# Dilated attention taken in steps of both heads, with scores on alternating row halves and the dense projections in one piece

## The chip, the cores and the metric

The kernel runs on all 8 cores of one Trainium2 chip. Each core computes two of the 16 sequences, by itself. The metric is the device time of the slowest core in microseconds, given as the median of several runs.

## What is computed

The layer takes `x` of 16 sequences x 2048 tokens x 1024 channels. Its first half is cut here to what matters:

```
proj = x @ w_in                      # q, k, v of 24 heads x 64, a Fourier input, two gates
for g, (window, dilation) in enumerate(((128, 1), (512, 4), (2048, 16))):   # 8 heads each
    # a query sees the keys at distance m*dilation, |m| <= 64
    p = exp(q @ k.T / 8 + bias);  out_g = p @ v / sum(p);  lse_g = log(sum(p))
attn  = softmax over g of lse_g, applied to out_g      # = (sum of p@v over g) / (sum of p over g)
y     = gate_a * (attn @ w_attn_out) + gate_f * (real 2-D DFT of the Fourier input @ w_fourier_out)
h     = layernorm(alpha * x + y @ w_out)
out   = layernorm(alpha * h + squared-relu MLP(h))
```

The softmax over the three dilations makes one quotient of the three unnormalised sums, so a pair of heads needs one accumulator over all three dilations and one division at the end.

## The kernel before

Every engine has its own program (TensorE, ScalarE, VectorE, GpSimd, and SP for DMA), with the order of the work written out by hand and counted semaphores between them (`Ev.tick`, `Ev.at`). Each engine takes its instructions in that order. For each of the two sequences the stages are: load and transpose `x`, with the values of group 0 and the first q and k; attention; Fourier branch; gates and merge; output projection, layer norm and MLP. The change is in attention, in the Fourier branch's loads, and at the end of the load stage.

Attention runs over 12 pairs k = (pp, g), with `PAIRS` in the order pp = 0..3, and in each g = 0, 1, 2 (dilations d = 1, 4, 16). A pair is two heads, e2 = 0 and 1, whose q and k lie on partitions 0 to 63 and 64 to 127 of the tile `qk`. Its tokens make 16 key chunks (visits), each with a query window of up to 256 columns (128 for d = 16).

An item is one head and one score bank: two visits for d = 1 and 4 (448 or 512 columns, 16 items in a pair), four visits for d = 16 (512 columns, 8 items). An item goes through four engines:

- TensorE `scores` (L333): 64 rows of q and k into a score bank (three in turn)
- ScalarE: exp from the bank into `PT` (L623; three buffers in turn)
- VectorE: `PT` times a table of exp(bias) (L817)
- TensorE `values` (L350): V with a column of ones, times `PT`, into output banks of 512 query positions of one head (three in turn); VectorE `add_out` copies them into `acc` for g = 0 (L771) and adds them for g = 1 and 2 (L782), 8 of these in a pair

TensorE's order within a pair is: scores of two items ahead; then for each item the scores two further on, a share of the dense work, the values of the item before. The dense work is the q and k projections of pair k + 1 (8 tiles of 8 matmuls with 512 columns, L291) and for k = 0 and 1 also the 16 value tiles of the next group (L279). It is cut into equal numbers of matmuls per item (`dense_rate`: 12, 4 or 8), and ScalarE moves a finished tile to `qk` or `V` (L568, L570). Dense tiles use two banks. Pair k + 1 starts when ScalarE has moved the last of its eight tiles.

After the third pair of a head pair pp, its denominators (row 64 of `acc`) are turned over (`denominators`, SP's queue): `acc` row to DRAM (`den_s`), back as 128 x 32 (`rd`), reciprocal on VectorE (L786), to DRAM (`rden_s`), and back as a broadcast over 64 partitions (`rbc`, 1 MB in one DMA). VectorE then makes eight products `attnT = acc * rbc` of 512 columns (L795). In the order of VectorE the reciprocal of pp - 1 stands behind the sixth item of the pair g = 0 of pp, and the products behind items 10 to 13 of it. For pp = 3 all this lies in the Fourier branch.

GpSimd's queue holds the weight loads `load_wqk`, which convert to bf16 and wait for the last projection of pair k - 2 before they refill its buffer, and, in the first sequence, between them `cast_weight`, which makes bf16 copies of the MLP's weights in DRAM.

In the Fourier branch TensorE multiplies by four DFT tiles of 1 MB (`dftb`), two buffers; the second two are loaded by SP after `denominators(3)`, and wait for TensorE to be done with the first two (L1092). The merge needs the products of pp = 3, and the Fourier result `reft`, whose two Nyquist rows come by DMA.

```
for ii, it in enumerate(its):
    if ii + 2 < len(its):
        scores(*its[ii + 2])
    for _ in range(dense_rate(k)):
        next(dense, None)
    if ii > 0:
        values(*its[ii - 1], (FIRST[k] + ii - 1) % 3)
```

Of the kernel before, what the change touches and what calls it, by code (L numbers as in the profile page):

```python
# [12 lines left out]
S = 2048  # L13
# [45 lines left out]
def visits_of(d):  # L59
# [4 lines left out]
    for c in range(16):  # L64
        seg, kc = c // nkc, c % nkc
        qa, qb = max(0, 128 * kc - 64), min(L, 128 * kc + 192)
        j0 = qa - (128 * kc - 64)
        if d == 16:
            bank_i, bcol = c // 4, 128 * (c % 4)
        else:  # L70
            bank_i, bcol = c // 2, 256 * (c % 2) + j0
        out.append((c, seg * L + qa, qb - qa, bank_i, bcol))
# [3 lines left out]
def emit(table):  # L76
# [65 lines left out]
    PT = at("PT", 192704, BF16, [3, 512])  # L142
    rd = at("rd", 195808, F32, [32])
    rbc = at("rbc", 196448, F32, [2, S], parts=64)
# [9 lines left out]
    dftb = at("dftb", 137248, BF16, [2, 8, 512])  # L154
# [17 lines left out]
    def ev(name):  # L172
# [9 lines left out]
    dft_in = [ev("dft_in%d" % i) for i in range(2)]  # L182
# [7 lines left out]
    den_out, den_in, rden_out, rden_in, nyq_in = (  # L190
        ev(n) for n in ("den_out", "den_in", "rden_out", "rden_in", "nyq_in"))
# [18 lines left out]
    OT = {}  # L210
    for d in VIS:
        for ot in range(4):
            of = [v[3] for v in VIS[d] if v[1] < 512 * (ot + 1) and v[1] + v[2] > 512 * ot]
            OT[d, ot] = (min(of), max(of))
    items = {d: [(e2, bi) for e2 in range(2) for bi in range(VIS[d][-1][3] + 1)] for d in VIS}

    def dense_tiles(k):

        out = [("v", k + 1, c) for c in range(16)] if k < 2 else []
        if k + 1 < 12:  # L220
            out += [("proj", k + 1, which, tq) for which in range(2) for tq in range(4)]
        return out

    def dense_rate(k):
        return (192 if k < 2 else 64 if k < 11 else 0) // len(items[GROUPS[PAIRS[k][1]][1]])

    def dense_done(k, ii):

        rate = dense_rate(k)
        return [t for j, t in enumerate(dense_tiles(k)) if (8 * j + 7) // rate == ii] if rate else []  # L230
# [11 lines left out]
    def tensor_program(pe):  # L242
# [66 lines left out]
        def dense_of(s, k):  # L309
            for n, t in enumerate(dense_tiles(k)):  # L310
                b = 6 + n % 2
                if t[0] == "v":
                    yield from v_tile(s, t[1], t[2], b)
                else:
                    yield from proj_tile(s, t[1], t[2], t[3], b)
# [998 lines left out]
```

## Time and profile before

| | |
|---|---|
| Time, median of 3 runs | 2483.66 us (2480.3 to 2486.26) |
| Profiled execution | 2486.26 us; span of its slowest core (core 2) 2484.6 us |
| Spans of the 8 cores | 2460.1 to 2484.6 us |
| TensorE busy | 2221.4 us (89% of the span) |
| VectorE busy | 1074.1 us (43%) |
| ScalarE busy | 780.7 us (31%) |
| Weight load of one pair (`wqk`), issue to landing | 7.7 us (median) |

The span runs from the first to the last instruction of the core. Busy time counts an engine's instructions; matmuls are pipelined, so a busy TensorE isn't one at its peak. "Granted clock" is the share of TensorE's full clock that it got. A row of waits or of the timeline tells in square brackets how long the engine stood idle and what released it.

### The profile page before, as it was taken

The page shows a single profiled execution, that of the slowest core. Times are in us where ns is not written, and L with a number is a line of the kernel's source. Part 1 is how long each engine was busy: PE and PEld are TensorE (multiplying, and loading weights), DVE is VectorE, ACT ScalarE, POOL GpSimd, SP SyncE. Part 2 cuts the span into 40 slices and gives each one's busy share as a digit, 9 for nine tenths or more (in the row PEclk, how much of TensorE's full clock was granted, in tenths as well). Part 3 has the DMA queues.
Part 4 walks back from the last instruction along what each step waited for, and adds up shares of the span by engine and source line. Part 5 has one row for each costly group of instructions (what it writes and reads, how often), then busy time and mean ns, then how long its engine had stood idle before and what let it go on. Part 6 is the DMA issues. An engine that isn't in the chain of part 4 may idle for free.

```text
span 2484.6 us, 33575 instructions; the slowest of 8 cores (2460.1 to 2484.6 us)
## 1 busy us (share of the span) xinstructions
PE 2221.4 (89%) x11166; PEld 1092.0 (44%) x11378; DVE 1074.1 (43%) x1928; ACT 780.7 (31%) x1434; POOL 171.3 (7%) x202
## 2 busy tenths in 40 slices
PE   2999887879979999999938999997999899999996
PEld 1554333524434444444424554444444344444443
DVE  0223554533454454545132246665344444444442
ACT  0544443312233232323013444542222422223220
POOL 0000000000000020202020000000000001011012
PEclk9999898889989999999969999998999899999998
DMA  9515445354324453535365011215212344544342
GB/s 190 113 26 68 70 69 86 81 127 76 58 85 165 141 178 129 188 122 180 120 142 142 9 18 35 44 27 137 69 26 68 110 153 146 176 140 166 135 155 101
DMA packets 51303, 265.41 MB, mean 107 GB/s; under 512 B 7794, under 2 KB 7922, under 8 KB 30716
## 3 DMA queue, kind: packets, MB, share of 16 engines
q1 hardware_dynamic: 37540, 207.16, 24.6%
q0 software_dynamic: 13600, 56.10, 14.3%
q8 instruction: 100, 1.64, 0.3%
q14 instruction: 63, 0.52, 0.1%
HBM read 302.27 MB, written 35.91 MB: 136 GB/s over the span
## 4 chain that ended last, share of the span: by engine, by line
PE 78%; DMA 13%; DVE 4%; issue 3%; ACT 1%; POOL 1%; SPq 0%; DVEq 0%; POOLq 0%; ACTq 0%
PE bank L520 17%; PE bank L507 17%; PE bank L291 11%; PE bank L441 9%; PE bank L279 7%; PE bank L452 5%; PE bank L462 4%; DMA xs<-x 3%; DMA den_s<-acc 3%; PE bank L333 3%; DMA rbc<-rden_s 2%; PE bank L350 2%; DMA rd<-den_s 1%; DMA rden_s<-rd 1%; PE bank L264 1%
## 5 line engine op out<-in xcount | busy, mean ns | idle before, releaser
L507 PE MATMUL bank<-h1T,wup 128*128 128x512 bf16 x2000 | 447.3, 381 | 14.8 <-ACT ah1T L679 8.6
L520 PE MATMUL bank<-hidT,wdn 128*128 128x512 bf16 x2016 | 446.0, 379 | 2.2 <-DMA wdn<-wdn_s 0.5
L291 PE MATMUL bank<-xT,wqk 128*128 128x512 bf16 x1482 | 377.8, 388 | 6.6 <-issue 4.5
L507 PEld LDWEIGHTS bank<-h1T,wup 128*128 128x128 bf16 x2048 | 200.7, 98 | 251.9 <-issue 19.6
L520 PEld LDWEIGHTS bank<-hidT,wdn 128*128 128x128 bf16 x2048 | 200.3, 98 | 241.1 <-issue 1.0
L703 ACT ACTIVATE hidT<-rr 128x512 bf16<-128x512 f32 x256 | 161.2, 630 | 359.8 <-DVE rr L955 359.0
L955 DVE TENSOR_SCALAR rr<-bank,pvec 128x512 f32<-128x512 f32 x256 | 189.6, 749 | 178.9 <-PE bank L507 174.3
L441 PE MATMUL bank<-xT,wg 128*128 128x512 bf16 x1000 | 230.5, 380 | 1.5 <-issue 0.3
L623 ACT ACTIVATE PT<-bank 128x448 bf16<-128x448 f32 (+1 forms) x320 | 177.6, 568 | 127.3 <-PE bank L350 102.9
L817 DVE TENSOR_TENSOR PT<-PT,tab 128x448 bf16<-128x448 bf16 (+1 forms) x320 | 129.3, 407 | 181.4 <-ACT PT L623 178.7
L291 PEld LDWEIGHTS bank<-xT,wqk 128*128 128x128 bf16 x1536 | 133.1, 99 | 164.9 <-issue 44.0
L279 PE MATMUL bank<-wv,xT 128*128 128x512 bf16 x744 | 181.9, 389 | 8.6 <-DMA xs<-x 7.0
L967 DVE SCALAR_TENSOR_TENSOR ah1T<-bank,pvec,ah1T 128x512 f32<-128x512 f32 x64 | 48.1, 751 | 313.1 <-PE bank L520 313.1
L875 DVE TENSOR_TENSOR t<-bank,gts 128x512 f32<-128x512 f32 x128 | 88.6, 692 | 197.2 <-PE bank L452 191.6
L782 DVE TENSOR_TENSOR acc<-bank,acc 65x512 f32<-65x512 f32 x128 | 135.5, 1067 | 73.2 <-PE bank L350 70.3
L350 PE MATMUL bank<-PT,V 128*65 128x192 bf16 (+3 forms) x864 | 120.8, 249 | 42.9 <-DVE PT L817 42.2
L664 ACT ACTIVATE gts<-bank 128x512 bf16<-128x512 f32 x128 | 76.2, 597 | 254.9 <-PE bank L441 254.9
L441 PEld LDWEIGHTS bank<-xT,wg 128*128 128x128 bf16 x1024 | 100.4, 98 | 121.7 <-issue 2.4
L350 PEld LDWEIGHTS bank<-PT,V 128*65 128x65 bf16 x864 | 85.0, 117 | 114.3 <-issue 58.7
L333 PE MATMUL bank<-qk 64*128 64x256 bf16 (+2 forms) x768 | 114.8, 254 | 15.9 <-ACT qk L568 12.2
L279 PEld LDWEIGHTS bank<-wv,xT 128*128 128x128 bf16 x768 | 88.5, 121 | 79.6 <-issue 21.3
L462 PE MATMUL bank<-wout,mergedT 128*128 128x512 bf16 x494 | 113.8, 383 | 5.1 <-DVE mergedT L878 4.2
(95 smaller groups left out, 1744.8 us busy)
## 6 DMA issues: line engine op xcount, KB each, us to landing
wup<-wup_s SPq DMA_DIRECT2D x64, 1024.0 KB, 5.9
wdn<-wdn_s SPq DMA_DIRECT2D x64, 1024.0 KB, 4.8
xs<-x SPq DMA_DIRECT2D x32, 512.0 KB, 5.1
xr<-x SPq DMA_DIRECT2D x32, 512.0 KB, 4.2
out<-zn SPq DMA_DIRECT2D x32, 512.0 KB, 6.8
wqk<-wqk POOLq DMA_DIRECT2D x24, 512.0 KB, 7.7
wup_s<-wup POOLq DMA_DIRECT2D x8, 1024.0 KB, 15.0
rbc<-rden_s SPq DMA_DIRECT2D x8, 1024.0 KB, 7.4
```

The costliest lines, as they stand in the source:

```text
L279: ins = pe.matmul(bk[:, :], xT[:, dc, t0:t0 + 127 * d + 1:d], wv[:, g % 2, dc, :], start=dc == 0, stop=dc == 7)
L291: ins = pe.matmul(bk[:, :], wqk[:, k % 2, which, dc, :], xT[:, dc, cs512(tq)], start=dc == 0, stop=dc == 7)
L333: ins = pe.matmul(bk[:, bcol:bcol + w], qk[r, k % 2, 1, c * 128:(c + 1) * 128], qk[r, k % 2, 0, q0:q0 + w], start=n == 0, stop=False, skip ...
L350: ins = pe.matmul(obank[e2, ot][0:65, pos - ot * 512:end - ot * 512], V[:, g, c, hg, :], PT[:, pb, bcol + pos - q0:bcol + end - q0], start ...
L441: ins = pe.matmul(bk[:, :], wg[:, 2 * (dc % 2) + af, kc, :], xT[:, kc, cs512(tq)], start=kc == 0, stop=kc == 7)
L462: ins = pe.matmul(bk[:, :], mergedT[:, dc, tok], wout[:, dc, half * 512:(half + 1) * 512], start=dc == 0, stop=dc == 7)
L507: ins = pe.matmul(bk[:, :], wup[:, n % 2, dc, j * 128:(j + 1) * 128], h1T[:, dc, :], start=dc == 0, stop=dc == 7)
L520: ins = pe.matmul(bk[:, :], wdn[:, n % 2, fc, :], hidT[:, fc, :], start=fc == 0, stop=fc == 31)
L623: act.activation(out=PT[:, n % 3, c0:c1], in_=bank[place[("score",) + key]][:, c0:c1], func=AF.Exp).then_inc(a_exp.sem, a_exp.tick(key))
L703: act.activation(out=hidT[:, fc, :], in_=rr[:, fc % 2, :], func=AF.Square).then_inc(a_sq.sem, a_sq.tick(key))
L782: dve.tensor_tensor(out=av, in0=sv, in1=av, op=ALU.add).then_inc(d_acc.sem, d_acc.tick(key))
L955: dve.tensor_scalar(out=rr[:, fc % 2, :], in0=bank[place[("up",) + key]][:, :], scalar1=pvec[:, BUP + fc:BUP + fc + 1], scalar2=0.0, op0=A ...
```

## The change

- Attention runs in steps instead of items: a step is what were two items, one of each head, so 8 steps in a pair for d = 1 and 4, 4 for d = 16 (`STEPS`).
- TensorE's order in a step n: scores of step n + 1, values of step n, then whole dense tiles (one; two for d = 16; two value tiles more in pairs 0 and 1). The scores alternate between the heads, that is between the two row halves, visit by visit, into two banks. Score banks are four, `PT` two buffers of both heads.
- An output bank holds 256 query positions of both heads instead of 512 of one; two banks in turn. For d = 1 and 4 the tiles are shifted by 64 positions, so that a step ends one tile and begins the next, and a pair has nine tiles (`pieces_of`, `tiles_of`). A tile of d = 4 that crosses a residue class is added in two instructions.
- The dense tiles run two ahead: the first two of pair k + 1 belong to pair k - 1, those of pair 1 to the load stage.
- The reciprocal moves to step 6 (of 0 to 7) of g = 0, the eight products one to each step of g = 1. `rbc` comes in four pieces of a quarter, two buffers.
- All four DFT tiles have buffers and are loaded without a wait, the last two between the two halves of the last denominators.

```diff
+def pieces_of(d, q0, w):
+    lead = 0 if d == 16 else 64
+    out = []
+    pos = q0
+    while pos < q0 + w:
+        t = (pos + lead) // 256
+        end = min(q0 + w, 256 * (t + 1) - lead)
+        out.append((t, pos + lead - 256 * t, pos, end - pos))
+        pos = end
+    return out
+def tiles_of(d, step):
+    if d == 16:
+        return (2 * step, 2 * step + 1)
+    return (7, 8) if step == 7 else (step,)
+def dense_step(k, i):
+    out = [("v", k + 1, c) for c in (2 * i, 2 * i + 1)] if k < 2 else []
+    per = 2 if PAIRS[k][1] == 2 else 1
+    for n in range(i * per, (i + 1) * per):
+        kk, m = (k + 1, n + 2) if n < 6 else (k + 2, n - 6)
+        if kk < 12:
+            out.append(("proj", kk, m // 4, m % 4))
     return out
...
+    STEPS = [(k, i) for k in range(12) for i in range(4 if PAIRS[k][1] == 2 else 8)]
+    LAST_PV = (11, 3, 1)
...
+            def scores(k, i):
+                if i == 0:
+                    pe.wait_ge(a_proj.sem, a_proj.at((s, k, 1, 3 if k > 0 else 2)))
...
+                for e2 in range(2):
+                    key = (s, k, i, e2)
+                    bks.append(take(("score",) + key, (a_exp, key), sturn[0] % 4))
+                    sturn[0] += 1
+                for n, (c, q0, w, _, bcol) in enumerate(vs):
+                    for e2 in range(2):
+                        r = slice(64 * e2, 64 * e2 + 64)
+                        ins = pe.matmul(bks[e2][:, bcol:bcol + w], qk[r, k % 2, 1, c * 128:(c + 1) * 128],
+                                        qk[r, k % 2, 0, q0:q0 + w], start=n == 0, stop=False, skip_group_check=True)
...
+                for part in range(2 if d == 16 else 1):
+                    for e2 in range(2):
+                        if part == 0:
+                            pe.wait_ge(d_mul.sem, d_mul.at((s, k, i, e2)))
+                        for (c, q0, w, _, bcol) in (vs[2 * part:2 * part + 2] if d == 16 else vs):
+                            for t, col, pos, n in pieces_of(d, q0, w):
+                                first = (k, t) not in obank
+                                if first:
+                                    obank[k, t] = take(("o", s, k, t), (d_acc, (s, k, t)), 4 + oturn[0] % 2)
...
+            scores(0, 0)
+            for n, (k, i) in enumerate(STEPS):
+                if n + 1 < len(STEPS):
+                    scores(*STEPS[n + 1])
+                values(k, i, n % 2)
+                for t in dense_step(k, i):
+                    for _ in (v_tile if t[0] == "v" else proj_tile)(s, *t[1:], b=6 + dturn[0] % 2):
+                        pass
...
+            for tq in range(2):
+                for _ in proj_tile(s, 1, 0, tq):
+                    pass
             attention(s)
...  (ScalarE)
+            exps(s, 0)
+            for n, (k, i) in enumerate(STEPS):
+                if n + 1 < len(STEPS):
+                    exps(s, n + 1)
+                for t in dense_step(k, i):
                     (v_out if t[0] == "v" else proj_out)(s, *t[1:])
...  (VectorE)
+            muls(s, 0)
+            for n, (k, i) in enumerate(STEPS):
                 pp, g = PAIRS[k]
+                if n + 1 < len(STEPS):
+                    muls(s, n + 1)
+                if g == 0 and pp > 0 and i == 6:
+                    reciprocals(s, pp - 1)
+                if g == 1 and pp > 0:
+                    product(s, pp - 1, i)
+                for t in tiles_of(GROUPS[g][1], i):
+                    add_out(s, k, t)
...  (SP)
         def load_dft(s, n):
-            if n >= 2:
-                sp.wait_ge(f_mm.sem, f_mm.at((s, "pq"[n % 2], 0, 2 if n % 2 == 0 else 1)))
-            sp.dma_start(out=dftb[:, n % 2], in_=dft_d[n // 2, n % 2]).then_inc(
-                dft_in[n % 2].sem, dft_in[n % 2].tick((s, n), 16))
+            sp.dma_start(out=dftb[n // 2][:, n % 2], in_=dft_d[n // 2, n % 2]).then_inc(
+                dft_in[n].sem, dft_in[n].tick(s, 16))
...
+        def rdenominators(s, pp):
             sp.wait_ge(d_rec.sem, d_rec.at((s, pp)))
             sp.dma_start(out=rden_s.rearrange("o (p j) -> (o p) j", j=32), in_=rd).then_inc(
                 rden_out.sem, rden_out.tick((s, pp), 16))
             sp.wait_ge(rden_out.sem, rden_out.at((s, pp)))
...
+            for q in range(4):
+                if q >= 2:
+                    sp.wait_ge(d_attn.sem, d_attn.at((s, pp, 2 * q - 3)))
+                elif pp > 0:
+                    sp.wait_ge(d_attn.sem, d_attn.at((s, pp - 1, 2 * q + 5)))
+                sp.dma_start(out=rbc[:, q % 2, :], in_=rden_s[:, q * H:(q + 1) * H].to_broadcast([64, H])).then_inc(
+                    rden_in[q % 2].sem, rden_in[q % 2].tick((s, pp, q), 16))
...
             denominators(s, 3)
             load_dft(s, 2)
             load_dft(s, 3)
+            rdenominators(s, 3)
```

## Rows read from the trace of the kernel before

**Rows 1.** The page's chain that ended last, by engine:

```profile
PE 78%; DMA 13%; DVE 4%; issue 3%; ACT 1%; POOL 1%; SPq 0%; DVEq 0%; POOLq 0%; ACTq 0%
```

**Rows 2.** Windows (start:end, length, busy times, granted clock): pairs 0, 1, 2, 4; 10 with 11.

```profile
111.07:163.17 52.10, 51.00 (x262) 25.81 (x269) 11.55 (x24) 22.71 (x40) 0.93 (x2) 1.00 0.23 31
163.17:214.90 51.73, 50.80 (x252) 28.94 (x258) 14.53 (x25) 22.06 (x40) 1.22 (x3) 1.00 0.23 32
214.90:234.09 19.19, 18.49 (x126) 9.93 (x129) 10.32 (x16) 8.79 (x16) 1.12 (x3) 1.00 0.94 109
272.87:296.35 23.48, 22.71 (x126) 10.50 (x129) 14.21 (x26) 12.49 (x24) 1.23 (x3) 1.00 0.46 68
1651.58:1686.83 35.25, 30.38 (x195) 15.69 (x198) 25.35 (x43) 17.05 (x32) 1.08 (x2) 0.89 0.01 1
```

**Rows 3.** Windows, sum of pairs 3, 6 and 9, first sequence:

```profile
sum 116.57, PE 83.06 PEld 36.44 DVE 51.07 ACT 40.06 POOL 3.80; mean PE 27.69 PEld 12.15 DVE 17.02 ACT 13.35 POOL 1.27
```

**Rows 4.** Windows, sum of pairs 3, 6 and 9, second sequence:

```profile
sum 83.62, PE 73.14 PEld 33.86 DVE 52.65 ACT 39.79 POOL 1.71; mean PE 24.38 PEld 11.29 DVE 17.55 ACT 13.26 POOL 0.57
```

**Rows 5.** Timeline of PE (start, length, line): items, and two pair starts.

```profile
111.07 0.79 PE L333 MATMUL bank<-qk 64*128 64x192 bf16 x6 [1.35 <-DVE qk L749]
...
281.49 0.35 PE L350 MATMUL bank<-PT,V 128*65 128x192 bf16 x2
...
1497.75 0.39 PE L333 MATMUL bank<-qk 64*128 64x256 bf16 x2
1498.07 1.04 PE L291 MATMUL bank<-xT,wqk 128*128 128x512 bf16 x4
1498.95 0.39 PE L350 MATMUL bank<-PT,V 128*65 128x256 bf16 x3
1499.26 0.39 PE L333 MATMUL bank<-qk 64*128 64x256 bf16 x2
...
1509.63 0.73 PE L333 MATMUL bank<-qk 64*128 64x192 bf16 x6 [0.53 <-ACT qk L568]
```

**Rows 6.** Timeline of ACT and DVE, pair 4 and pair 3:

```profile
281.75 0.60 ACT L570 ACTIVATE qk<-bank 128x512 bf16<-128x512 f32 x1 [0.72 <-PE bank L291]
282.24 0.54 ACT L623 ACTIVATE PT<-bank 128x448 bf16<-128x448 f32 x1
282.89 0.39 DVE L817 TENSOR_TENSOR PT<-PT,tab 128x448 bf16<-128x448 bf16 x1 [0.97 <-ACT PT L623]
283.41 1.08 DVE L782 TENSOR_TENSOR acc<-bank,acc 65x512 f32<-65x512 f32 x1
...
1496.44 0.69 DVE L771 COPY acc<-bank 65x512 f32<-65x512 f32 x1
1499.98 1.28 DVE L795 TENSOR_TENSOR attnT<-acc,rbc 64x512 bf16<-64x512 f32 x2 [2.85 <-DMA rbc<-rden_s]
```

**Rows 7.** Chain that ended last (start, length, what): pair 9, first sequence.

```profile
394.93 15.33 DMA den_s<-acc
410.32 5.22 DMA rd<-den_s
```

**Rows 8.** The same chain: pair 3, second sequence.

```profile
1484.07 4.02 DMA den_s<-acc
...
1490.95 1.40 DMA rden_s<-rd
1492.41 7.41 DMA rbc<-rden_s
```

**Rows 9.** Timeline of PE and DVE and the chain, Fourier branch of both sequences:

```profile
517.57 3.55 PE L405 MATMUL bank<-dftb,AB 128*128 128x512 bf16 x7 [15.61 <-DMA dftb<-dft]
...
1707.33 6.41 DMA rden_s<-rd
...
1721.26 5.01 DVE L795 TENSOR_TENSOR attnT<-acc,rbc 64x512 bf16<-64x512 f32 x8 [14.01 <-DMA rbc<-rden_s]
...
1723.64 8.20 PE L405 MATMUL bank<-dftb,AB 128*128 128x512 bf16 x23 [8.26 <-DMA dftb<-dft]
...
1743.75 1.72 PE L452 MATMUL bank<-attnT,wao 128*128 128x512 bf16 x4 [2.00 <-DMA reft<-nyq]
```

More of the change, by code:

```diff
@@ L320, in attention @@
                 pp, g = PAIRS[k]
                 d = GROUPS[g][1]
-                vis = VIS[d]
-                its = items[d]
-                obank = {}
-                def scores(e2, bi):
-                    key = (s, k, e2, bi)
-                    bk = take(("score",) + key, (a_exp, key), sturn[0] % 3)
-                    sturn[0] += 1
-                    vs = [v for v in vis if v[3] == bi]
-                    r = slice(64 * e2, 64 * e2 + 64)
-                    for n, (c, q0, w, _, bcol) in enumerate(vs):
-                        ins = pe.matmul(bk[:, bcol:bcol + w], qk[r, k % 2, 1, c * 128:(c + 1) * 128],
-                                        qk[r, k % 2, 0, q0:q0 + w], start=n == 0, stop=False, skip_group_check=True)
-                    ins.then_inc(score.sem, score.tick(key))
@@ L357, in attention @@
[L357 to L359 removed]
+                if i == 0 and k == 0:
                     pe.wait_ge(d_v.sem, d_v.at((s, 0, 15)))
                     pe.wait_ge(a_v.sem, a_v.at((s, 0, 14)))
[L362 removed]
+                elif i == 0 and k < 3:
                     pe.wait_ge(a_v.sem, a_v.at((s, g, 15)))
[L364 to L365 removed]
@@ L366, in attention @@
-                dense = dense_of(s, k)
-                for ii, it in enumerate(its):
-                    if ii + 2 < len(its):
-                        scores(*its[ii + 2])
-                    for _ in range(dense_rate(k)):
-                        next(dense, None)
-                    if ii > 0:
-                        values(*its[ii - 1], (FIRST[k] + ii - 1) % 3)
-                for _ in dense:
-                    pass
-                values(*its[-1], (FIRST[k] + len(its) - 1) % 3)
+                vs = [v for v in VIS[d] if v[3] == i]
@@ L784, in reciprocals @@
+            ins.then_inc(d_acc.sem, d_acc.tick((s, k, t)))
         def reciprocals(s, pp):
@@ L850, in fourier @@
             reciprocals(s, 3)
-            for part in range(4):
-                products(s, 3, part)
+            for n in range(8):
+                product(s, 3, n)
             dve.wait_ge(d_attn.sem, d_attn.at((s, 3, 7)))
```

247 lines of the change are left out of this document (102 added, 145 removed).

## The prediction

> **What bounds the kernel now.** First the chain that ended last: TensorE holds 78% of it, DMA 13% [rows 1]. So nearly all of TensorE's work lies on the path, and some transfers do. Then the windows, one for each pair of attention. The reader is to see that pairs with the same work don't take the same time: the three pairs 3, 6 and 9 (d = 1) take 116.57 us in the first sequence [rows 3] and 83.62 us in the second [rows 4], while a pair of d = 4 takes 23.48 at a granted clock of 1.00 [rows 2]. An item of d = 1 without a wait is 1499.26 - 1497.75 = 1.51 us [rows 5], 16 of them 24.2, so about 200.2 - 6 x 24.2 = 55 us in these pairs are waits. The timeline of VectorE tells which: it stands in front of a product until `rbc` lands [rows 6], and the chain before that is the denominators' way through DRAM [rows 7, 8]. Everything behind the product on VectorE waits too, the next multiplication by the table, so `values`, so TensorE. Elsewhere attention is TensorE's own time: in [rows 5] an item is 0.32 scores, 0.88 dense (four matmuls of 0.216), 0.31 values. 512 columns stream in 0.216, so scores and values each hold about 0.10 us that isn't streaming: the change between 64 and 128 rows, twice an item.
>
> **The steps on TensorE.** Per step, both heads: scores 0.22 if the two halves stream side by side, 0.43 if one after the other as now (bounds; no row has two halves in turn). I take 0.22, since a score matmul names 64 of 128 rows [rows 5] and the two heads write different banks. Two changes of row mode 0.20 instead of four. Values: 1024 columns 0.43 and 0.01 for the split pieces (1024 value matmuls a sequence instead of 864; three pieces in 0.31 in [rows 5] show that a cut is nearly free). Dense 8 x 0.216 = 1.73.
> - d = 1: 0.22 + 0.20 + 0.44 + 1.73 = 2.59, two items now 3.02.
> - pairs 0 and 1, 24 dense matmuls: 6.04 and (448 columns) 5.96.
> - d = 16, 16 dense: 4.32.
> - d = 4: 0.19 + 0.20 + 0.39 + 1.73 = 2.51, but see below.
>
> The Trainium skill (TensorEngine Tiling (Array Packing), Tiling Modes, Key Properties) says that different tiles of the array work independently, and that a change of the mode, not of the tile, drains the engine. The 0.10 us at each change of mode agrees with the second half; no run here shows the first.
>
> **The ring of two output banks.** This wait is new. From its third matmul, `values` of step n writes the bank that tile n - 1 had, so it waits for `add_out` of n - 1; behind it on TensorE stands the step's dense tile. On VectorE that add comes after the multiplications for step n and, in g = 1, after a product. From the start of a TensorE step: ScalarE begins to move the last dense tile at 281.75 - 281.49 = 0.26, the first exp at 0.75 (0.49 later), the second at 1.24, which ends at 1.78; multiplication from 1.89 (0.11 later) [rows 5, 6]. Then mul 0.39, product 0.64, add 1.08, each a little overlapped: the bank is free at about C = 4.0 for d = 4, and at 1.94 + 0.42 + 0.69 = 3.1 for d = 1 [rows 6]. From the release TensorE has 0.23 of values and 1.73 of dense to the next step. So the release falls C - T into the next step, T = (C - T) + 1.96, and T = (C + 1.96)/2: 3.0 for d = 4, 2.53 for d = 1. For d = 1 the 2.59 above stands; for d = 4 the ring sets 3.0, where two items take 23.48/8 = 2.94 now. d = 16 has 3.0 us of VectorE (two mul, two adds) in 4.32: no wait. In pairs 0 and 1 a step is twice the ring: none.
>
> **Sum for attention**, per sequence, against [rows 2]:
> - Start: two tiles more in the load stage 3.45, but the wait of 1.35 for the last move [rows 5] is covered by them: +2.2. The first step waits 2.0 for its own exp and mul, since only the scores of one more step lie between.
> - Pair 0: 8 x 6.04 + 2.0 = 50.3 (now 52.1). Pair 1: 47.7 (51.7). Together -5.8.
> - Pairs 2, 5, 8: 4 x 4.32 = 17.3; 0.8 in the first step, where the last two of nine tiles of d = 4 are added first; 1.0 in the last, where the scores of the next pair wait for the tile just computed to be moved (0.26 + 0.60 and the signal). 19.1 (19.2), -0.3 for three. The other eight waits of this kind at pair starts (0.53 idle in [rows 5]) go.
> - Pairs 4, 7: 24.0 (23.5), +1.0 for two.
> - Pairs 10 and 11: six steps of 3.0, two of VectorE's 2.5, four of its 3.0 = 35, as now (35.25): the two tiles moved out were no bound here.
> - Pairs 3, 6, 9 without waits: 3 x (8 x 2.59 + 0.2) = 62.8.
>
> The first five come to -2.9 a sequence.
>
> **The denominators.** They leave at the start of g = 0, as now. The reciprocal's place is now 6 x 2.59 + 2.3 = 17.8 us on, the first product's 8 x 2.59 + 2.3 = 23. Second sequence: `rd` is back 6.5 us on (1484.07 to about 1490.5), no wait. First sequence, worst: 15.33 + 5.22 = 20.6 [rows 7], a wait of 2.8; but its weight traffic on GpSimd's queue is now released about 5 us earlier, so I take 1 us for all three. After the reciprocal 1.40 [rows 8] and a quarter of `rbc`: between 1.4 (16 KB) and 7.41 (1 MB), by size 2.9: 22.5, in time for 23. Pieces 3 and 4 wait on SP for products 2 and 4, three steps ahead of use; behind them on SP stand only the next denominators, 60 us later. So pairs 3, 6, 9 fall by 116.6 - 63.8 = 52.8 and 83.6 - 62.8 = 20.8. A pair's weights are asked for after the sixth of eight tiles as before and used a pair later, some 20 us against a landing of 7.7: nothing.
>
> **Fourier branch.** TensorE idles 15.61 and 8.26 us for the third DFT tile [rows 9]. It is now issued some 12 us earlier, in both sequences in time or nearly. What is late next is VectorE: reciprocal, `rden_s` (6.41 us, now queued behind 2 MB of DFT tiles, some 3 us later), then four quarters of `rbc`, of which the last two wait for products, then products (5.01 us) and `reft`. By its own steps the last product ends near 1727 instead of 1726.3, but then all 16 `reft` operations run through (9.6 us) and the Nyquist rows land near 1739 instead of 1743.7: -4. In the first sequence `rbc` met the DFT tiles and took 11 us; quarters after them: -10. Bounds: 0 to -24 for both.
>
> **Sum.** 2 x -2.9 - 52.8 - 20.8 - 14 = -93.4. The profiled execution took 2486.3, so 2392.9; it lies 2.6 above the median of the runs, so 2390.
>
> **Rivals.**
> - *The halves don't overlap.* 0.2 us more in 24 steps of d = 1, 16 of pairs 0 and 1, 12 of d = 16; the ring hides it in d = 4. 10.7 a sequence: 2411. For it: every score row so far streams one column a cycle. Against: rows and banks differ.
> - *The ring is longer than read*, C by 1 us (adds of two short runs slower than 1.08, a later exp): T rises by 0.44 in 24 steps, 0.5 in 24, 0.2 in 12, 25 a sequence: 2440. For it: only one step of look-ahead, two banks. Against: every duration is in [rows 6]. The Trainium skill (TensorEngine Tiling (Array Packing), Performance Considerations, PSUM Bottleneck) says that tiling speeds up TensorE but not what empties the banks; the 3.0 us of d = 4 is that rule at work in one kind of pair, this rival in two.
> - *The denominators are still late*, so that the move does half of what it says: half of 55 us stays, 2418. For it: 7 to 15 us for 16 KB in the first sequence shows that the queue, not the size, sets them. Against: the place moved from 8 to 17.8 us.
> - *Slower: each change of the row half is paid like a change of mode.* Place: 3 changes in each of 64 steps, 7 in 16, 608 in all. Price: 0.10 each by the switch in [rows 5] up to 0.27, with the rest of the matmul's flight (0.39 long at a pace of 0.216) uncovered. At 0.27 it adds 164 to 2411, of which the ring and pair 11 hide 28: 2547. It decides from 0.16 each. Against: the 0.10 belongs to a change of 64 to 128 rows.
>
> **Numbers.** Forecast 0.55; no overlap 0.18; longer ring 0.13; denominators late 0.08; price per half 0.06. All but the last are faster; of that 0.04 slower, 0.01 same, and one in a hundred to same for what I don't see: faster 0.93, same 0.02, slower 0.05 (0.2%, about 5 us, is what a measurement can tell). The low end: the ring absent in d = 4 (-16) and the full 24 in the Fourier branch (-10), cut to 2368; the high end 2438 holds all but the longest ring and the last rival.
>
> **What would show it.** Steps of 2.6 us in pair 3, 3.0 in pair 4, 4.3 in pair 5, 6.0 in pair 0; score matmuls of the two halves starting in twos; VectorE without a wait at the reciprocal; TensorE waiting for `acc` adds in d = 4 and nowhere else; no wait for the third DFT tile, but one for the Nyquist rows. Wrong it is if scores take 0.43 or more a step, if adds stand on the chain in d = 1, or if pair 3 of the first sequence is over 24 us.

## The result, and the profile after

The changed kernel takes 2441.5 us (median) where the kernel before takes 2482.8: a ratio of 0.9833, with a 95% interval of 0.9814 to 0.9852. It is faster, by 41 us where 93 were forecast, and lies 3.5 us above the forecast range. Some runs fell into a slower state of the chip, in which a die has a lower clock; medians, ratios and ranges, here and below, leave them out (the times of the changed kernel are 2439.4 to 2443.8).

The profiled execution took 2443.84 us, its slowest core (core 3) 2442.3. Its chain that ended last, by engine (page of the changed kernel); the line of before is in [rows 1]:

```profile
PE 79%; DMA 10%; DVE 5%; issue 3%; ACT 2%; POOL 1%; SPq 0%; DVEq 0%; POOLq 0%; ACTq 0%
```

DMA lost 3 points of 13, and VectorE won one. Transfers are still on the path; the windows tell where. They show core 3 of the changed kernel (start:end, length, then busy times, the granted clock third from the end): pairs 0, 1 and 2; the sum of pairs 3, 6, 9 in the first and in the second sequence; pair 4 and the sum of pairs 4 and 7 in the first sequence; their sum in the second; pairs 10 with 11 there.

```profile
116.28:167.92 51.64, 50.53 (x277) 24.98 (x278) 12.30 (x27) 22.38 (x41) 1.24 (x2) 0.97 0.40 54
167.92:216.02 48.10, 48.10 (x277) 28.09 (x277) 14.81 (x28) 21.45 (x40) 1.24 (x2) 1.00 0.25 33
216.02:234.51 18.49, 17.44 (x127) 8.61 (x126) 11.04 (x16) 8.69 (x16) 1.22 (x2) 1.00 0.69 94
...
sum 63.24, PE 62.74 PEld 30.30 DVE 34.60 ACT 37.19 POOL 2.47; mean PE 20.91 PEld 10.10 DVE 11.54 ACT 12.39 POOL 0.82
...
sum 62.52, PE 62.52 PEld 30.32 DVE 34.20 ACT 37.19 POOL 1.40; mean PE 20.84 PEld 10.11 DVE 11.40 ACT 12.40 POOL 0.47
...
255.34:294.39 39.05, 23.62 (x149) 10.75 (x149) 19.34 (x37) 11.86 (x24) 1.24 (x2) 0.83 0.42 73
...
sum 77.67, PE 47.26 PEld 21.51 DVE 38.68 ACT 23.83 POOL 2.47; mean PE 23.63 PEld 10.75 DVE 19.34 ACT 11.91 POOL 1.24
...
sum 57.83, PE 48.11 PEld 21.93 DVE 37.51 ACT 23.80 POOL 1.40; mean PE 24.05 PEld 10.96 DVE 18.75 ACT 11.90 POOL 0.70
...
1613.48:1647.68 34.20, 24.18 (x190) 12.90 (x189) 28.15 (x51) 14.58 (x29) 0.00 (x0) 0.86 0.10 31
```

The reader is to see two things. The three pairs with d = 1 are within 0.6 us of the forecast: 116.57 and 83.62 [rows 3, 4] are now 63.24 and 62.52, both almost wholly TensorE's busy time. And the pairs with d = 4 behind them, 23.48 each before [rows 2], are now 39.05 in the first sequence, with a granted clock of 0.83. Pairs 3, 6 and 9 gave 53.3 and 21.1 us in the two sequences, and pairs 4 and 7 took back 30.7 and 10.9 (77.67 and 57.83 against 47.0): over half of that gain was lost again. Much of the wait was not taken away; it moved one pair further.

The timeline of TensorE in the changed kernel (start, length, line; where an idle time stands ahead, it is in brackets with what ended it) shows the steps of pairs 3 and 4:

```profile
237.06 0.39 PE L340 MATMUL bank<-qk 64*128 64x256 bf16 x4
...
237.85 1.89 PE L303 MATMUL bank<-xT,wqk 128*128 128x512 bf16 x8
239.68 0.39 PE L340 MATMUL bank<-qk 64*128 64x256 bf16 x4
...
258.00 0.36 PE L340 MATMUL bank<-qk 64*128 64x192 bf16 x4
258.29 0.35 PE L364 MATMUL bank<-PT,V 128*65 128x256 bf16 x2
271.65 0.68 PE L364 MATMUL bank<-PT,V 128*65 128x64 bf16 x4 [13.00 <-DVE acc L795]
272.14 3.60 PE L303 MATMUL bank<-xT,wqk 128*128 128x512 bf16 x8
```

A step of d = 1 is 239.68 - 237.06 = 2.62, and its four score matmuls (four of 256 columns) take 0.39, as two did in [rows 5]. In the second step of pair 4 values gets as far as its second matmul, and the third stands 13 us for the bank that `add_out` on VectorE has not emptied. Behind it the eight dense matmuls take 3.60 instead of 1.89; a window over 271.65 to 275.68 gives a granted clock of 0.50, the level of 1.2 GHz, after those 13 idle microseconds. In the second sequence the same matmul, at 1481.62, stands only 3.10 us, and the eight dense matmuls behind it, at 1482.15, take 3.60 again (granted clock 0.50 from 1482.9 to 1487.0).

VectorE in the same stretch, in its timeline, stands in front of the first product:

```profile
252.17 0.34 DVE L801 RECIPROCAL rd<-rd 128x32 f32<-128x32 f32 x1
...
270.08 0.68 DVE L811 TENSOR_TENSOR attnT<-acc,rbc 64x512 bf16<-64x512 f32 x1 [12.61 <-DMA rbc<-rden_s]
270.69 0.82 DVE L795 TENSOR_TENSOR acc<-bank,acc 65x384 f32<-65x384 f32 x1
...
1480.05 0.68 DVE L811 TENSOR_TENSOR attnT<-acc,rbc 64x512 bf16<-64x512 f32 x1 [2.70 <-DMA rbc<-rden_s]
```

The reciprocal has no wait, as forecast; the add that frees the bank stands behind the product. The chain of waits names what the product waited for, first in pairs 3 and 4 of the first sequence, then of the second:

```profile
252.59 13.71 DMA rden_s<-rd
...
266.36 3.56 DMA rbc<-rden_s
...
1472.47 3.47 DMA rden_s<-rd
```

16 KB written to DRAM took 13.71 us, where the row of before has 1.40 [rows 8]. The timeline of GpSimd tells what went out just ahead of it:

```profile
229.70 0.72 POOL L1020 DMA_DIRECT2D wqk<-wqk  x1 [23.86 <-PE bank L303]
230.41 0.51 POOL L1015 DMA_DIRECT2D wup_s<-wup  x1
250.75 0.73 POOL L1020 DMA_DIRECT2D wqk<-wqk  x1 [19.84 <-PE bank L303]
251.48 0.51 POOL L1015 DMA_DIRECT2D wup_s<-wup  x1
```

A weight load (512 KB as it lands) and a cast of 1 MB are released when TensorE has done the sixth dense tile of a pair, which is the last of the next pair's eight: once ahead of pair 3, and again behind its step 5, at 250.75. The reciprocal goes out behind step 6, at 252.6. In the second sequence there is the load and no cast, and the write takes 3.47.

### The profile page after: what moved, and what is told of

It is laid out like the page before. It is cut to its first block, busy times and chain, and to the rows that moved or that the text cites. A ratio compares the mean times of both kernels' runs of the same rounds, so it can differ in the third digit from the quotient of the medians.

```text
span 2442.3 us, 34067 instructions; the slowest of 8 cores (2421.5 to 2442.3 us)
## 1 busy us (share of the span) xinstructions
PE 2195.9 (90%) x11538; PEld 1074.8 (44%) x11538; DVE 1073.1 (44%) x1968; ACT 768.2 (31%) x1434; POOL 171.4 (7%) x202
## 4 chain that ended last, share of the span: by engine, by line
PE 79%; DMA 10%; DVE 5%; issue 3%; ACT 2%; POOL 1%; SPq 0%; DVEq 0%; POOLq 0%; ACTq 0%
PE bank L522 18%; PE bank L509 17%; PE bank L303 11%; PE bank L443 9%; PE bank L291 7%; PE bank L454 5%; PE bank L464 4%; DMA xs<-x 3%; PE bank L364 3%; DMA rden_s<-rd 2%; PE bank L340 2%; DMA rbc<-rden_s 1%; DMA den_s<-acc 1%; PE bank L276 1%; DVE acc L795 1%
## 5 line engine op out<-in xcount | busy, mean ns | idle before, releaser
L509 PE MATMUL bank<-h1T,wup 128*128 128x512 bf16 x2048 | 452.5, 381 | 10.1 <-ACT ah1T L685 7.7
L303 PE MATMUL bank<-xT,wqk 128*128 128x512 bf16 x1536 | 363.7, 385 | 0.0
L443 PE MATMUL bank<-xT,wg 128*128 128x512 bf16 x1024 | 237.7, 386 | 12.1 <-DVE reft L879 12.1
L303 PEld LDWEIGHTS bank<-xT,wqk 128*128 128x128 bf16 x1536 | 146.0, 99 | 157.3 <-issue 7.4
L982 DVE SCALAR_TENSOR_TENSOR ah1T<-bank,pvec,ah1T 128x512 f32<-128x512 f32 x64 | 48.1, 751 | 313.1 <-PE bank L522 313.1
L625 ACT ACTIVATE PT<-bank 128x448 bf16<-128x448 f32 (+1 forms) x320 | 164.5, 572 | 17.4 <-PE bank L340 17.2
L364 PE MATMUL bank<-PT,V 128*65 128x128 bf16 (+3 forms) x1024 | 112.0, 240 | 64.4 <-DVE acc L795 54.9
L364 PEld LDWEIGHTS bank<-PT,V 128*65 128x65 bf16 x1024 | 78.7, 115 | 102.5 <-issue 98.7
L291 PEld LDWEIGHTS bank<-wv,xT 128*128 128x128 bf16 x768 | 90.5, 121 | 74.3 <-issue 15.2
L276 PE MATMUL bank<-identf,xs 128*128 128x128 f32 x256 | 40.2, 310 | 83.5 <-DMA xs<-x 83.4
L1039 POOL TENSOR_TENSOR st<-st,mhalf 128x1 f32<-128x1 f32 x64 | 35.1, 548 | 1043.9 <-DVE st L905 1043.9
```

The source lines that it names most:

```text
L291: ins = pe.matmul(bk[:, :], xT[:, dc, t0:t0 + 127 * d + 1:d], wv[:, g % 2, dc, :], start=dc == 0, stop=dc == 7)
L303: ins = pe.matmul(bk[:, :], wqk[:, k % 2, which, dc, :], xT[:, dc, cs512(tq)], start=dc == 0, stop=dc == 7)
L364: ins = pe.matmul(obank[k, t][0:65, 256 * e2 + col:256 * e2 + col + n], V[:, g, c, 2 * pp + e2, :], PT[:, par, e2, bcol + pos - q0:bcol + ...
L443: ins = pe.matmul(bk[:, :], wg[:, 2 * (dc % 2) + af, kc, :], xT[:, kc, cs512(tq)], start=kc == 0, stop=kc == 7)
L509: ins = pe.matmul(bk[:, :], wup[:, n % 2, dc, j * 128:(j + 1) * 128], h1T[:, dc, :], start=dc == 0, stop=dc == 7)
L625: act.activation(out=PT[:, n % 2, e2, c0:c1], in_=bank[place[("score",) + key]][:, c0:c1], func=AF.Exp).then_inc(a_exp.sem, a_exp.tick(key))
```

## The experiments

The theory after the result: the steps are as forecast, and the missing gain is the write and the broadcast of the reciprocals, which the new place puts right behind a release of weight traffic. Rivals: the place of the reciprocal alone, the order of the score matmuls, the bank ring, the Fourier branch.

**1. The reciprocal one step earlier.**

```
-                if g == 0 and pp > 0 and i == 6:
+                if g == 0 and pp > 0 and i == 5:
                     reciprocals(s, pp - 1)
```

> The changed kernel with one edit: the reciprocal of a head pair stands behind step 5 of the pair g = 0 instead of step 6. Theory (the reciprocals' way back through DRAM queues behind the weight load and the weight cast that GpSimd issues when the sixth dense tile of that pair is done, at the end of step 5): the 16 KB write of the reciprocals now leaves just ahead of that load and takes 1.4 to 2 us instead of 13.7 and 12.9 in the first sequence and 3.5 in the second; VectorE's waits of about 12.6 us in front of the first product go for the first two head pairs, the third gets a wait of some 3 us at the reciprocal itself (its denominators are back 18 us after the pair's start, the place is now at 15.3). Sum: some 25 to 30 us less, 2410 to 2420. Rival A (the round trip through DRAM is slow by itself in this stage, whatever lies beside it): the write still takes over 10 us, the wait in front of the first product shrinks by the 2.6 us of one step, about 2435. Rival B (the products' place in g = 1 is what costs, by the two output banks): no change within 5 us.

Measured: 2431.9 to 2438.8 us, ratio 0.9802 (0.9780 to 0.9824). The chain of this kernel in pairs 3 and 4, and VectorE's row:

```profile
249.76 1.45 DMA rden_s<-rd
251.28 18.30 DMA rbc<-rden_s
```

```profile
269.74 0.68 DVE L811 TENSOR_TENSOR attnT<-acc,rbc 64x512 bf16<-64x512 f32 x1 [12.52 <-DMA rbc<-rden_s]
```

The write is back at 1.45, as the theory said, and then the broadcast takes 18.30, which it did not: the wait is the same, and the 25 to 30 us did not come. The weights go out at 250.40, 1.06 us behind the reciprocal, and the transfer issued next behind them is the slow one. So the write itself is not slow, and one step is too little. In the first sequence the waits stay (12.52 and 11.41); in the second they are gone (0.17 at most).

**2. The casts out of the way.** The casts released in pairs 3 and 6, and one of the two released in pair 8 ahead of pair 9, are not issued there; they follow in a later iteration.

```
-                if k >= 1:
+                for _ in range({0: 0, 5: 0, 8: 0, 11: 0, 6: 2, 9: 2}.get(k, 1)):
                     cast_weight()
```

> The changed kernel with one edit: the three weight casts (first sequence) that are released in the middle of the pairs 3, 6 and 9 are issued together with the next cast instead, so that only the load of the next q and k weights is released there, as in the second sequence. Theory with the cast as the larger part: the write of the reciprocals takes about 3.5 us in the first sequence, as in the second, instead of 13.7 and 12.9; pair 4 and pair 7 of the first sequence take about 26 us instead of 35; 18 to 22 us less, 2420 to 2425. Theory with the weight load as the larger part: the write still takes some 8 to 10 us, 5 to 10 us less. Rival (slow round trip by itself): no change.

Measured: 2426.8 to 2428.8 us, ratio 0.9774 (0.9756 to 0.9792). The chain and VectorE in the first sequence:

```profile
252.82 3.83 DMA rden_s<-rd
256.72 3.91 DMA rbc<-rden_s
```

```profile
260.79 0.68 DVE L811 TENSOR_TENSOR attnT<-acc,rbc 64x512 bf16<-64x512 f32 x1 [3.08 <-DMA rbc<-rden_s]
```

The first sequence now looks like the second: write 3.83, wait 3.08. The cast made the difference between the sequences. The time is 2 us and more above what the theory had (2420 to 2425).

**3. The weight load too, at two distances.** The casts as in 2, and the load that is released in pairs 3 and 6 held until a later tile is projected, one of the pair whose projection comes next: tile 0 in the first run, tile 2 in the second.

```
                 pool.wait_ge(proj_mm.sem, proj_mm.at((s, k - 2, 1, 3)))
+            if k in (6, 9):
+                pool.wait_ge(proj_mm.sem, proj_mm.at((s, k - 1, 0, 0)))   # second run: 0, 2
```

> The casts moved as in the run before that moved them alone, and the weight load that is released in pairs 3 and 6 also held back, until the first tile of the pair after next is projected (behind step 0 of pair 4 or 7). Theory: the load of 512 KB alone makes the 3 us that are left; then the reciprocals' write takes about 1.4 us, the first quarter of the broadcast under 3, and VectorE has no wait in front of the first product of pairs 4 and 7, in either sequence. Each wait of 3 us cost about 4 us of TensorE, four of them 16: 2412 us (2406 to 2418). Rival: the 3 us belong to the way through DRAM whatever else is on the queues: no change, about 2428, and the write stays at 3.5 to 4 us.

> The run before with the weight load held two tiles longer. Two tiles of the next pair are projected ahead of its turn, so the tile named there was projected in step 6 of pair 3, and the load was released 2.6 us later than before, onto the first quarter of the broadcast; now it is released behind step 0 of pair 4 or 7, about 6 us after the reciprocal. Theory: the write takes 1.5 us, the first quarter under 3, no wait in front of the first product in either sequence, steps of d = 4 of 3.1 us from the first: 2412 us (2406 to 2418). It may meet the third quarter, which is issued behind the second product; if that waits, 2420. Rival: without any weight traffic the broadcast of a quarter still takes 4 us or more, and the wait of 3 us stays: 2426 to 2430.

Measured: the first 2423.2 to 2429.8 us, ratio 0.9771 (0.9758 to 0.9784), no better than the casts alone; the expectation had put the place wrong, since two tiles of a pair are projected ahead of its turn, and the load came one step later only. The second 2410.5 us (2408.2 to 2413.5), ratio 0.9692 (0.9669 to 0.9714), the time of its theory; the first quarter of the broadcast takes 4.13 where the theory had under 3, and short waits are left. The chain of the first of them:

```profile
250.78 1.51 DMA rden_s<-rd
252.36 8.38 DMA rbc<-rden_s
```

and of the second, with VectorE's row and the window of pair 4:

```profile
251.11 1.43 DMA rden_s<-rd
252.60 4.13 DMA rbc<-rden_s
```

```profile
256.89 0.68 DVE L811 TENSOR_TENSOR attnT<-acc,rbc 64x512 bf16<-64x512 f32 x1 [0.89 <-DMA rbc<-rden_s]
```

```profile
253.87:279.31 25.44, 21.51 (x149) 10.17 (x149) 19.38 (x37) 11.86 (x24) 2.44 (x4) 1.00 0.42 80
```

Five kernels now differ only in the weight traffic and in when it is released, measured from the reciprocal of pair 3 in the first sequence:

| kernel | load out, from the reciprocal | cast with it | write of 16 KB | first quarter of `rbc` | wait at the product |
|---|---|---|---|---|---|
| changed kernel | -1.42 us | yes | 13.71 | 3.56 | 12.61 |
| reciprocal earlier | +1.06 | yes | 1.45 | 18.30 | 12.52 |
| casts elsewhere | -1.42 | no | 3.83 | 3.91 | 3.08 |
| load +1 step | +1.17 | no | 1.51 | 8.38 | 5.23 |
| load +3 steps | +6.45 | no | 1.43 | 4.13 | 0.89 |

The delay is of the transfer that follows the release, and grows with the bytes released. With both out of the way pair 4 takes 25.44 at a clock of 1.00, where the forecast had 24.0: 0.89 is the wait that is left, and the steps behind it take 3.1 in the mean against 3.0. In the second sequence of this run the first product of pairs 4 and 7 still waits 1.85 and 1.39. The Trainium skill (DMA: Bandwidth & Descriptors, Issuing engines are not separate DMA queues) says that transfers started by SP and by GpSimd run on the same 16 DMA engines and interleave. The table agrees: the write and the load are issued by different engines, and the write takes 13.71 or 1.43 us by what the other engine has out.

**4. The scores of a step head by head.** The two loops of `scores` exchanged, so that two matmuls of one row half are issued ahead of two of the other.

```
-                for n, (c, q0, w, _, bcol) in enumerate(vs):
-                    for e2 in range(2):
+                for e2 in range(2):
+                    for n, (c, q0, w, _, bcol) in enumerate(vs):
```

> The changed kernel with one edit: the scores of a step are issued one head after the other, not alternating between the row halves. Theory (alternating halves run side by side, which hides half of the scores' columns): steps of d = 1 go from 2.61 to about 2.82 us, of d = 16 from 4.35 to 4.57, of pairs 0 and 1 from 6.05 to 6.25, d = 4 with products stays near 3.1; 52 steps a sequence, 10.9 us, less about 1.7 in each of three pairs because the wait in front of the first product shrinks: 12 to 22 us more in both sequences, 2455 to 2465. Rival (the gain of a step comes from the fewer changes of row mode alone, not from the alternation): no change, 2443.

Measured: 2442.6 to 2444.3 us, ratio 0.9836 (0.9818 to 0.9854): no change, and the expectation missed. TensorE's timeline of this kernel:

```profile
241.02 0.40 PE L340 MATMUL bank<-qk 64*128 64x256 bf16 x4
...
243.63 0.40 PE L340 MATMUL bank<-qk 64*128 64x256 bf16 x4
```

The group of four still takes 0.40 and the step 2.61. So the order of issue, in turn or two and two, does not matter here; whether the halves overlap at all, the next run says.

**5. All scores on one row half.** The scores of both heads are taken from the first head's half; the second head's scores are left out.

```
-                        r = slice(64 * e2, 64 * e2 + 64)
+                        r = slice(0, 64)
```

> The changed kernel, but the scores of both heads are computed from the q and k of the first head, so from the same row half (the second head's scores are left out; the count and size of the matmuls stay). Theory (two halves stream side by side, in whatever order they are issued, and this is worth half of the scores' columns in a step): scores take 0.43 us a step instead of 0.22; steps of d = 1 go from 2.61 to 2.82, of d = 16 from 4.35 to 4.57, of pairs 0 and 1 from 6.05 to 6.26, d = 4 stays near 3.1: 52 steps a sequence, 22 us in both, less up to 10 us because the wait in front of the first product shrinks with longer steps: 2454 to 2465. Rival (the shorter step comes from fewer changes of row mode alone): no change.

Measured: 2461 us (2458.5 to 2462.4), ratio 0.9916 (0.9898 to 0.9933). TensorE's timeline:

```profile
241.41 0.61 PE L340 MATMUL bank<-qk 64*128 64x256 bf16 x4
...
244.24 0.61 PE L340 MATMUL bank<-qk 64*128 64x256 bf16 x4
```

The group takes 0.61 instead of 0.39, the step 2.83 instead of 2.62. The overlap is real and worth 0.21 us a step, some 19 us in all, where the rival of no overlap had 2411 - 2390 = 21. The run took what its theory said (2454 to 2465). The Trainium skill (TensorEngine Tiling (Array Packing), Tiling Modes, Key Properties) says that different tiles of the array work independently; here the trace agrees, with 0.39 against 0.61.

**6. The products two pairs after the denominators.** From d = 4 to d = 16, two in a step.

```
-                if g == 1 and pp > 0:
-                    product(s, pp - 1, i)
+                if g == 2 and pp > 0:
+                    product(s, pp - 1, 2 * i)
+                    product(s, pp - 1, 2 * i + 1)
```

> The changed kernel with one edit: the eight products of a head pair stand two to each step of the pair g = 2 instead of one to each step of g = 1. Theory (two costs of the old place: the wait for the reciprocals' way back, and the ring of two output banks through exp, multiplication, product and add): the product has 20 us more, so no wait in front of it; the ring of d = 4 loses 0.64 us of VectorE, half of which shows: steps from 3.12 to about 2.8 us; d = 16 has 2.7 + 1.3 = 4.0 us of VectorE in 4.35 and stays. Pairs 4 and 7: 35 to 22.5 us in the first sequence, 25 to 26 to 22.5 in the second. Sum 33 to 38 us less, about 2406. Rival (VectorE's own sum is the bound of d = 4, not the ring): steps of d = 4 fall by the whole 0.64 to TensorE's 2.55. Rival (d = 16 is then VectorE-bound, 4.4 or more): 4 to 8 us of it are given back, 2412.

Measured: 2401.5 to 2403.3 us, ratio 0.9672 (0.9649 to 0.9694). The windows of pairs 4 and 5 in this kernel:

```profile
255.49:277.11 21.62, 21.50 (x150) 10.31 (x150) 13.91 (x29) 11.85 (x24) 1.24 (x2) 1.00 0.66 103
277.11:297.10 19.99, 18.13 (x126) 8.77 (x126) 16.29 (x26) 8.69 (x16) 1.24 (x2) 1.00 0.74 108
```

Here the reciprocal stays where it was and nothing else moves: the write still takes 14.6 us, but the late transfers have a pair more, the wait ahead of the first product is gone, and the clock is back at 1.00. Pair 4 falls from 39.05 to 21.62, below the forecast's 24.0, and TensorE is busy in 21.50 of it: without its product the ring of d = 4 holds nothing up. Pair 5 gives 1.3 back.

**7. The old places.** The reciprocal behind step 2 and the products two per step in steps 4 to 7 of g = 0, near where the kernel before had them.

```
-                if g == 0 and pp > 0 and i == 6:
+                if g == 0 and pp > 0 and i == 2:
                     reciprocals(s, pp - 1)
-                if g == 1 and pp > 0:
-                    product(s, pp - 1, i)
+                if g == 0 and pp > 0 and i >= 4:
+                    product(s, pp - 1, 2 * i - 8)
+                    product(s, pp - 1, 2 * i - 7)
```

> The changed kernel with one part undone: the reciprocal stands behind step 2 of g = 0 and the products two to each of its steps 4 to 7, about where the kernel before had them. Theory (the steps gain by themselves; the new places run into the weight load and cast released at the end of step 5, and hold the ring of d = 4): the reciprocal waits 7 to 10 us in the first sequence and not at all in the second, the write takes 1.4 us, the broadcast about 4 and is done before the weight load starts; d = 4 steps fall to 2.7: pairs 3 of the first sequence 29 instead of 21 us, pair 4 21.6 instead of 35, in the second sequence 21.5 and 21.6 instead of 21 and 26: 20 to 30 us less than the changed kernel, 2412 to 2422. Rival (the move of reciprocal and products was a gain by itself, and undoing it brings the old waits back): 2450 or more.

Measured: 2430.1 and 2431.5 us, ratio 0.9795 (0.9769 to 0.9822), some 10 below the changed kernel: between its theory (2412 to 2422) and its rival (2450 or more). The interval touches that of the changed kernel, but in these two runs the slowest core of each die takes 2421.6 to 2430.0 us, and 2435.5 to 2442.3 there. VectorE's rows at the first and the third reciprocal of the first sequence (the second waits 4.75):

```profile
244.52 0.35 DVE L801 RECIPROCAL rd<-rd 128x32 f32<-128x32 f32 x1 [5.16 <-DMA rd<-den_s]
...
394.79 0.35 DVE L801 RECIPROCAL rd<-rd 128x32 f32<-128x32 f32 x1 [13.13 <-DMA rd<-den_s]
```

With the old places the wait is at the reciprocal, in all three pairs; with the new ones at the product. That the release just ahead of the pair makes the first, as the release in it makes the second, is read from the order of issue, and no run tests it. So the gain over the kernel before did not come from the new places, but from the rest of the change, the steps above all; against the old places the new ones lost some 10 us.

**8. The Fourier branch in another order.** The denominators go out ahead of the DFT tiles, the reciprocal stands behind the third fold, and the first half of the broadcast ahead of the second two tiles.

```
+            denominators(s, 3)
...
-            denominators(s, 3)
+            rdenominators(s, 3, (0, 1))
...
-            rdenominators(s, 3)
+            rdenominators(s, 3, (2, 3))
```

> The changed kernel with one edit in the Fourier branch: SP issues the last denominators ahead of the DFT tiles, the reciprocals and the first two quarters of the broadcast between the first two tiles and the last two, and the last two quarters after them; VectorE takes the reciprocal after the third fold instead of after the eighth. Theory (the branch is now set by the denominators' way behind 2 MB of DFT tiles on the same queue, then products and the reft operations, while TensorE stands ready): the way out takes 2 to 4 us instead of 16 to 17, the write of the reciprocals starts some 15 us earlier, the products end before TensorE's last DFT matmul, TensorE's wait for reft (9.7 us in the first sequence, 2.4 in the second) goes and the merge starts 6 us (second sequence) to 13 us (first) earlier: about 18 us less, 2424. Rival (the DFT tiles are needed first): TensorE waits for the first tile or the third instead, 5 to 10 us a sequence, and the sum is 0 to -8.

Measured: 2437.0 us, ratio 0.9824 (0.9803 to 0.9845). TensorE's timeline in the first sequence:

```profile
463.82 11.29 PE L393 MATMUL bank<-wfc,xeo 128*128 128x260 bf16 x80 [9.32 <-DVE xeo L859]
...
506.02 1.74 PE L454 MATMUL bank<-attnT,wao 128*128 128x512 bf16 x4 [1.98 <-DMA reft<-nyq]
```

The waits ahead of the merge are down to 1.98, and 9.32 us of waiting came up for the folds, which stand behind the reciprocal on VectorE (it waits 13.15 for `rd`). The theory (2424) missed, since the denominators' way out still takes 16.7 us where it had 2 to 4. The chain shows its second half:

```profile
451.27 10.66 DMA rd<-den_s
```

GpSimd sends two weight loads of 1 MB at 444.59 and 445.15, behind the last `values`, and the write to `den_s` leaves at 445.24: again a release just ahead. The DFT tiles follow `rd` within 1 us, and no run tells which of the two it meets. The branch is 2.3 us shorter in the first sequence (62.0 from its first matmul to the merge's first product, against 64.3) and 3.9 longer in the second (60.7, 56.8). The time lies where its rival had it (up to 8 us less), the intervals of the two ratios overlap, and no gain is shown.

**9. Together, for the best kernel.** Products in d = 16 and the reciprocal at the first step of d = 4, once with the order of 8 and once without.

> The products two to each step of g = 2, the reciprocal at the first step of g = 1, and the Fourier order of the run before in one kernel. Theory (three places at which VectorE waited for a transfer that stood behind others): the 35 us that the products' place alone gave, 18 us of the Fourier branch, and the 8 us that VectorE still waited at the reciprocal of the third head pair in the first sequence: about 2380. Rival (the gains are the same microseconds, the path just moves to the Fourier branch's weight loads): no better than 2395.

> Products two per step of d = 16 and the reciprocal at the first step of d = 4, the order in the Fourier branch as in the changed kernel: the best version without its other order of the last denominators. Theory: the other order gains in the first sequence what it loses in the second, so this one takes the same, 2396 to 2402 us. Rival: the other order is worth 4 to 6 us in the best version, as it was by itself: 2402 to 2406.

Measured: with it 2393.8 to 2401.4 us, ratio 0.9659 (0.9632 to 0.9686), so its theory (2380) missed and its rival came; without it 2402.4, ratio 0.9675 (0.9663 to 0.9688), at the border of its theory and its rival. The intervals overlap, with each other and with run 6, so neither the later reciprocal nor the order is shown to add anything. All three beat both kernels, by some 80 us and 40.

## Why the prediction was wrong, by its steps

The forecast went by the profiled runs: -93.4. The two that are compared here differ by 2486.3 - 2443.8 = 42.5, so about 51 are missing.

- **Steps on TensorE: right.** Forecast 2.59, 4.32, 6.04 and 5.96; measured 2.61, 4.35, 6.06 and 6.00. Pairs 3, 6, 9 at 63.2 and 62.5 against 63.8 and 62.8; pair 0 51.6 against 50.3, pair 1 48.1 against 47.7, pair 2 18.5 against 19.1. The scores overlap (run 5). The 1024 value matmuls that the forecast gave to a sequence are those of both; only the 0.01 for the split pieces rests on them.
- **The ring: right where nothing else waits.** In d = 4 with the weight traffic moved 25.44 a pair against 24.0, of which 0.89 is a wait for `rbc`, and steps of 3.1 against 3.0; pairs 10 and 11 34.2 in the second sequence against 35. In d = 1 no add stands on the chain.
- **The denominators: the step that failed.** Its first half held: `rd` is back ahead of the reciprocal everywhere but in pair 9 of the first sequence, which waits 0.57. The second half, `rbc` there at "22.5, in time for 23", was built on a write of 1.40 from the second sequence of before [rows 8]; the write took 13.71, and the first quarter of `rbc` landed 35.4 us behind the start of pair 3. I saw that the place of the release mattered for the way there ("released about 5 us earlier") and did not ask it for the way back: the sixth dense tile of the pair is done in step 5, and the reciprocal leaves in step 6. The forecast asked of that weight load only whether it lands in time for its own use ("nothing"), not what it does to the transfer behind it. Its signs of being wrong looked at pair 3, where the wait was gone. Forecast 48.0 for pairs 4 and 7; measured 77.7 and 57.8, so 29.7 and 9.8 of the 51. Pair 4 holds 13 us of wait (3.1 in the second sequence), the matmuls at half clock behind it, and then steps that alternate between 2.6 and 3.4 to 3.8, 3.1 in the mean. Moving the traffic alone gave back 2441.5 - 2410.5 = 31, moving the product, which also shortens the ring, 39.
- **The Fourier branch: mechanism right, size too large.** The wait for the third DFT tile is gone and VectorE is late next, as said. From the branch's first matmul to the merge's first product it fell from 68.6 to 64.3 and from 57.8 to 56.8, -5.2 against -14. The terms: the write of the reciprocals took 10.93 us in the first sequence, where 6.41 and "some 3 us later" gave 9.4, and the quarters came apart. The timelines of VectorE and TensorE after show it, the first sequence and then the second:

```profile
492.81 2.49 DVE L811 TENSOR_TENSOR attnT<-acc,rbc 64x512 bf16<-64x512 f32 x4 [19.64 <-DMA rbc<-rden_s]
498.05 2.49 DVE L811 TENSOR_TENSOR attnT<-acc,rbc 64x512 bf16<-64x512 f32 x4 [2.75 <-DMA rbc<-rden_s]
...
1688.13 1.29 DVE L811 TENSOR_TENSOR attnT<-acc,rbc 64x512 bf16<-64x512 f32 x2 [2.31 <-DMA rbc<-rden_s]
1690.18 1.29 DVE L811 TENSOR_TENSOR attnT<-acc,rbc 64x512 bf16<-64x512 f32 x2 [0.77 <-DMA rbc<-rden_s]
```

```profile
503.41 5.90 PE L443 MATMUL bank<-xT,wg 128*128 128x512 bf16 x16 [9.67 <-DVE reft L879]
513.16 1.87 PE L454 MATMUL bank<-attnT,wao 128*128 128x512 bf16 x4 [3.85 <-DMA reft<-nyq]
...
1704.50 1.86 PE L454 MATMUL bank<-attnT,wao 128*128 128x512 bf16 x4 [3.92 <-DMA reft<-nyq]
```

  A broadcast of four pieces with products between them has two or three waits where one of 1 MB had one: 2.75 us more in the first sequence, on the chain that ended last, and 3.08 in the second, where that chain holds TensorE's DFT matmuls and then `reft`, so that this wait is not shown to cost its length. What orders the loads better stays open; run 8 only exchanged one wait for another.
- **Start of attention:** +2.2 forecast a sequence, +3.0 and +2.2 measured (18.3 and 17.4 from the first projection to the first score, 15.3 and 15.2 before).

These misses add up: 39.5 for pairs 4 and 7, 8.8 for the Fourier branch, 0.8 for the start, about 2 for the other pairs of attention. Of the rivals, the one that came is "the denominators are still late", which had 2418 and 0.08: right that the queue sets these transfers, not their size, wrong about where. It had taken the way out as the place; on the way back 39.5 us stayed, where it priced 28.

## What to carry over

A transfer that is moved to give it more time is to be held against every other release of traffic in the stretch that it now crosses, not only those around its old place: here a 16 KB write went from 1.4 to 13.7 us because a weight load and a cast, 1.5 MB together, go out 1.4 us ahead of it. Look up the releaser of each load (which instruction's end, in which step) as carefully as the instructions themselves. Where the consumer is cheap and its data late, moving the consumer one stage back (run 6, 39 us) gave at least as much as the best release of the queues found here (31 us; the intervals of the two ratios overlap), provided the engine that takes it has room there.

## What the runs showed of the hardware

Score matmuls on two row halves overlap whether they are issued in turn or two and two: 0.39 and 0.40 us for four of 256 columns, 0.61 when all are on one half. A DMA of 16 KB that took 1.43 us with the load held back took 3.83 behind a load of 512 KB and 13.71 behind that load and a cast of 1 MB. After 13 us without work TensorE was granted 0.50 for 4 us, and eight matmuls took 3.60 instead of 1.89; after 3.10 us without work they took 3.60 too, and after 2.33 us (second run of 3, second sequence) 2.77. So each wait cost more than its length, and the one of 3.10 us lost as much clock as the one of 13.
